# Gate and up expert weights loaded two units at a time, four rows to a partition

**Trace summary.** One profiled execution on the slowest core, in us unless ns is written; L12 is line 12 of the kernel. 1 busy time (PEld: TensorE's weight loads), 2 busy tenths in 40 slices (PEclk: granted clock), 3 DMA queues, 4 the chain that ended last, 5 costly groups with the idle time before them and its releaser, 6 DMA issues.

```text
span 2451.9 us, 40280 instructions
## 1 busy us (share of the span) xinstructions
PE 2371.4 (97%) x13287; PEld 2069.4 (84%) x13287; DVE 1740.1 (71%) x2299; ACT 1429.8 (58%) x1819; POOL 15.8 (1%) x26
## 2 busy tenths in 40 slices
PE   8999896999999999999999999999999999999999
PEld 8989685887888878789999798989898888888887
DVE  5676565988989889757777657777878566666664
ACT  5444343877868778665555545555554465565553
POOL 1000000000000000000000000000000000000000
PEclk9999898999999999999999999999999999999999
DMA  6444453999989999665555665444444655555555
GB/s 210 141 133 149 133 180 114 351 350 313 378 295 374 328 334 371 205 187 167 168 182 169 195 191 165 147 154 154 152 148 143 182 183 179 180 163 181 174 177 163
DMA packets 279402, 506.49 MB, mean 207 GB/s; under 512 B 30976, under 2 KB 37648, under 8 KB 279024
## 3 DMA queue, kind: packets, MB, share of 16 engines
q1 hardware_dynamic: 277904, 499.66, 62.4%
q0 software_dynamic: 1376, 5.24, 0.7%
HBM read 502.55 MB, written 2.10 MB: 206 GB/s over the span
## 4 chain that ended last, share of the span: by engine, by line
PE 85%; DVE 5%; ACT 4%; issue 2%; DVEq 2%; DMA 1%; ACTq 1%; SPq 0%; POOL 0%
PE out_ps L321 75%; PE mix L1400 2%; DVE w_lo L265 2%; ACT w_hi L260 2%; PE mix L963 2%; PE mix L445 1%; PE mix L561 1%; PE mix L995 0%; DVE work L1275 0%; PE out_ps L2175 0%; DVEq L1557 0%; ACTq L1463 0%; PE mix L570 0%; PE mix L1707 0%; PE out_ps L2171 0%
## 5 line engine op out<-in xcount | busy, mean ns | idle before, releaser
L265 DVE TENSOR_TENSOR w_lo<-raw,w_hi 128x1024 fp32r<-128x1024 f32 x756 | 921.0, 1227 | 564.1 <-ACT w_hi L260 539.5
L260 ACT ACTIVATE w_hi<-raw 128x1024 fp32r<-128x1024 f32 x756 | 799.5, 1059 | 740.6 <-PE out_ps L321 694.2
L321 PE MATMUL out_ps<-w_hi,x_hi 128*128 128x512 f32 x1616 | 643.3, 398 | 1.6 <-DVE x_lo L974 1.6
L321 PE MATMUL out_ps<-w_hi,x_lo 128*128 128x512 f32 x1616 | 632.1, 391 | 0.0
L321 PE MATMUL out_ps<-w_lo,x_hi 128*128 128x512 f32 x1616 | 631.4, 391 | 0.0
L321 PE MATMUL out_ps<-x_hi,w_hi 128*128 128x256 f32 x1408 | 406.8, 289 | 10.7 <-ACT work L1187 5.5
L321 PE MATMUL out_ps<-x_lo,w_hi 128*128 128x256 f32 x1408 | 401.2, 285 | 0.0
L321 PE MATMUL out_ps<-x_hi,w_lo 128*128 128x256 f32 x1408 | 401.0, 285 | 0.0
L321 PEld LDWEIGHTS out_ps<-w_hi,x_lo 128*128 128x128 f32 x1616 | 304.5, 188 | 64.9
L321 PEld LDWEIGHTS out_ps<-w_hi,x_hi 128*128 128x128 f32 x1616 | 305.2, 189 | 61.4 <-issue 1.8
L321 PEld LDWEIGHTS out_ps<-w_lo,x_hi 128*128 128x128 f32 x1616 | 305.2, 189 | 59.8
(11 more groups left out here) (364 smaller groups left out, 1939.3 us busy)
## 6 DMA issues: line engine op xcount, KB each, us to landing
raw<-rec_w_in SPq DMA_DIRECT2D x384, 256.0 KB, 2.9
raw<-att_w_in SPq DMA_DIRECT2D x256, 256.0 KB, 2.9
raw<-w_in SPq DMA_DIRECT2D x128, 256.0 KB, 3.0
raw<-w_gate SPq DMA_DIRECT2D x128, 256.0 KB, 4.4
raw<-w_up SPq DMA_DIRECT2D x128, 256.0 KB, 5.0
work<-w_gate SPq DMA_DIRECT2D x128, 256.0 KB, 4.2
work<-w_up SPq DMA_DIRECT2D x128, 256.0 KB, 4.9
raw<-w_down SPq DMA_DIRECT2D x128, 256.0 KB, 4.5
```

Of the source, the lines that this page charges most:

```text
L260: act.activation(w_hi[:, slot], raw_at(rslot), ACT.Copy).then_inc(high_ready, 1)
L265: dve.tensor_tensor(w_lo[:, slot], raw_at(fl.raw_slot(j)), w_hi[:, slot], ALU.subtract).then_inc(low_ready, 1)
L321: mm = pe.matmul(o, lhs, rhs, start=first and q == 0, stop=k == last and q == 2, skip_group_check=by_channel)
```

**Timings so far.**

| | before |
|---|---|
| time, median of 3 (range) | 2463.78 us (2463.51 to 2464.75) |
| the profiled execution: own time | 2453.72 us |
| the profiled execution: span | 2451.9 us |
| mean granted TensorE clock | 0.986 |
| busy: TensorE matmul / weight load | 97% / 84% |
| busy: VectorE / ScalarE | 71% / 58% |
| HBM traffic, mean over the span | 206 GB/s |

**Task.**

```python
def hier_moe(x, w_grp, b_grp, w_exp, b_exp, w_gate, w_up, w_down):
    ...
    combine = jnp.sum(jax.nn.one_hot(eid, N_EXPERTS, dtype=jnp.float32) * top_w[..., None], axis=1)
    hg = jnp.einsum('td,edf->tef', x, w_gate)      # 32 experts, 2048 x 256 each
    hu = jnp.einsum('td,edf->tef', x, w_up)        # 32 experts, 2048 x 256 each
    hid = jax.nn.silu(hg) * hu * combine.astype(x.dtype)[..., None]
    return jnp.einsum('tef,efd->td', hid, w_down)
```

**Patch.** Two gate/up units are loaded together, by four DMAs of 256 KB. Each takes one matrix and one half of the partitions (0 to 63 or 64 to 127), with four neighbouring rows of 256 values to a partition: 4096 contiguous bytes in HBM, which land as 4096 contiguous bytes over two neighbouring raw slots. The raw memory is laid out as pairs of slots for that, so a slot is now two pieces of 512 values with 512 others between them. Both units of a pair have data in every one of the two halves, so ScalarE waits for both slots' semaphores before the first of the two. The load of a pair waits until the second of its slots is free. The tokens are regrouped in steps of four rows in place of two, to match.

```diff
-        raw = sb("raw", [P, RING, UNIT_K, W])
+        raw = sb("raw", [P, RING // 2, UNIT_K, 2, W])
...
-        more_raw = [wk(a, UNIT_K * W).rearrange("p (r n) -> p r n", r=UNIT_K) for a in (9216, 10240, 4096, 5120)]
+        raw_pairs = [raw[:, 0], raw[:, 1]] + [wk(a, 2 * UNIT_K * W).rearrange("p (r s n) -> p r s n", r=UNIT_K, s=2)
+                                              for a in (9216, 4096)]
 
         def raw_at(slot):
-            return raw[:, slot] if slot < RING else more_raw[slot - RING]
+            return raw_pairs[slot // 2][:, :, slot % 2, :]
+
+        def load_pair(sp, fl, j, sources, behind):
+
+            slot = fl.raw_slot(j)
+            sp.wait_ge(low_ready, fl.unit(j + 1) + 1 + RING - behind)
+            for r, src in enumerate(sources):
+                for s in range(2):
+                    half = slice(s * (P // 2), (s + 1) * (P // 2))
+                    sp.dma_start(raw_pairs[slot // 2][half, r], src[half].rearrange("p (s n) -> p s n", s=2)).then_inc(
+                        raw_ready[slot + s], 16)
...
-        def high(act, fl, j):
+        def high(act, fl, j, paired=False):
             slot, rslot = fl.slot(j), fl.raw_slot(j)
             act.wait_ge(raw_ready[rslot], fl.turn(j))
+            if paired and rslot % 2 == 0:
+                act.wait_ge(raw_ready[rslot + 1], fl.turn(j + 1))
...
-            return a.rearrange("p (u c r) -> p u r c", r=UNIT_K, c=P)
+            return a.rearrange("p (u c r) -> p u r c", r=2 * UNIT_K, c=P)
...
-                    for j in range(UNITS):
+                    for j in range(0, UNITS, 2):
...
-                        load_unit(sp, fl, j, [
-                            m[bass.ds(row + j * UNIT_K * P, UNIT_K * P), :].rearrange("(p r) f -> p (r f)", p=P)
+                        load_pair(sp, fl, j, [
+                            m[bass.ds(row + j * UNIT_K * P, 2 * UNIT_K * P), :].rearrange("(p r) f -> p (r f)", p=P)
                             for m in (gates, ups)], behind=DEEP)
```

More of the change, by code:

```diff
@@ L254, in load_chunk, with high_paired, high_paired_until, high_paired_from @@
             fl.next(units)
-        def high(act, fl, j):
+        def high(act, fl, j, paired=False):
             slot, rslot = fl.slot(j), fl.raw_slot(j)
             act.wait_ge(raw_ready[rslot], fl.turn(j))
+            if paired and rslot % 2 == 0:
+                act.wait_ge(raw_ready[rslot + 1], fl.turn(j + 1))
             act.wait_ge(unit_used, fl.unit(j) + 1)
             act.activation(w_hi[:, slot], raw_at(rslot), ACT.Copy).then_inc(high_ready, 1)
+        def high_paired(act, fl, j):
+            high(act, fl, j, True)
+        def high_paired_until(act, fl, j):
+            high(act, fl, j, j < UNITS)
+        def high_paired_from(act, fl, j):
+            high(act, fl, j, j >= UNITS)
         def low(dve, fl, j):
@@ L908, in route_rows @@
             for t in range(NT):
-                m = dve.tensor_tensor(xn[:, t, at_].rearrange("p (u r c) -> p u r c", r=UNIT_K, c=P), by_unit(h[:, t, at_]),
+                m = dve.tensor_tensor(xn[:, t, at_].rearrange("p (u r c) -> p u r c", r=2 * UNIT_K, c=P), by_unit(h[:, t, at_]),
                                       by_unit(gain_row[:, at_]), ALU.mult)
@@ L1057, in down_high @@
                 act.activation(e_hi[:, c * W:(c + 1) * W], chunk_ps(fl)[:, 0, :], ACT.Copy).then_inc(dn_hi, 1)
-            splits(high, act, fl, hooks={3: select_high})
+            splits(high_paired, act, fl, hooks={3: select_high})
             with fl.loop(act, PER_GROUP // 2 - 1, 2 * UNITS, 2) as ep:
                 for s in range(2):
-                    splits(high, act, fl, hooks={0: lambda: silu(ep * 2 + s, s), 4: lambda: hid_high(ep * 2 + s, s)})
+                    splits(high_paired, act, fl, hooks={0: lambda: silu(ep * 2 + s, s), 4: lambda: hid_high(ep * 2 + s, s)})
             for e, s in ((PER_GROUP - 2, 0), (PER_GROUP - 1, 1)):
-                splits(high, act, fl, hooks={0: lambda: silu(e, s), 4: lambda: hid_high(e, s)})
+                splits(high_paired if s == 0 else high_paired_until, act, fl,
+                       hooks={0: lambda: silu(e, s), 4: lambda: hid_high(e, s)})
             row = lambda b: lambda: gather_act(act, i + 1, b)
@@ L1067, in moe_act @@
             splits(high, act, fl, hooks={0: lambda: down_high(1), 3: row(2), 7: row(3)})
-            splits(high, act, fl, hooks={0: lambda: down_high(2)}, hold=1)
+            splits(high_paired_from, act, fl, hooks={0: lambda: down_high(2)}, hold=1)
             down_high(3)
-            splits_held(high, act, fl, 1)
+            splits_held(high_paired_from, act, fl, 1)
         def moe_dve(dve, fl, i):
@@ L1995, in sum_act @@
             for c in range(D // W):
-                splits(high, act, fl, hooks=late_hooks(c, late, {0: head, 1: second}.get(c)),
+                splits(high_paired_from if c == CHUNKS - 1 else high, act, fl, hooks=late_hooks(c, late, {0: head, 1: second}.get(c)),
                        hold=hold if c == D // W - 1 else 0)
```

**Outcome.** Change in run time: +7.4%.

| | before | after |
|---|---|---|
| time, median (range) | 2463.65 us (2446.81 to 2464.75) | 2642.89 us (2640.27 to 2643.42) |
| ratio to before, 95% interval | 1 | 1.0743 (1.0696 to 1.0789) |
| span of the profiled execution | 2451.9 us | 2641.4 us |
| mean granted TensorE clock | 0.986 | 0.981 |
| busy: TensorE matmul / VectorE / ScalarE | 97% / 71% / 58% | 92% / 66% / 54% |

A forecast was written before the change was run, and what follows sets the result against it. TensorE was taken to bound the experts' stage, with nearly no room in the load queue. Slower half-partition loads add 3.5 us an expert, 112 us over 32 experts: 2464 + 112 = 2576 us, range 2456 to 2740 us.

The forecast's parts named there:

- TensorE bounds the stage: Experts' gate/up stage: 48 matmuls take 10.91 us of 11.13 us an expert; the queue already moves 383 GB/s at 104.9% share.
- The later start of a pair's loads: Gate/up loads start up to one unit (1.36 us) later; eight slots give 10.9 us, so that lateness alone should fit.
- A quarter of the rate is lost: Gate/up loads to half the partitions: 287 GB/s, 14.6 us an expert, 3.5 us over 11.13.
- The guess: Gate/up load queue: neighbouring DMAs to opposite halves overlap in part, so about a quarter of the rate is lost.
- the bound of 21.9 us: Gate/up loads, worst case: half of 383 GB/s, 21.9 us an expert; half the rate would cost 345 us.
- The loss counts in full for all 32 experts: Experts' stage: 3.5 us more for each of 32 experts, 112 us in sum.
- the term of 112 us: Experts' stage: predicted total loss over 32 experts at 287 GB/s, added to 2464 us.
- The Trainium skill's 196 GB/s: Gate/up loads: partitions 0 to 63 reach 8 of 16 ports; without overlap 21.4 us an expert, about 2790 us.
- The strongest way to no loss: Gate/up queue still brings 384 GB/s, TensorE stays at 11.13 us an expert, 2462 us; chance of within 0.2% 0.26.

**Why the prediction was right in direction and short in size.**

The main cause of the 179 us: each gate/up load of 256 KB goes to the low or the high 64 partitions, and the full queue then brings 234 GB/s where it brought 383. An expert's 4.19 MB take 17.93 us in place of 11.13, and the load queue takes TensorE's place as the bound. With the same pairs and waits, but every DMA over all 128 partitions, the kernel took 2465.59 us in packets of 2048 bytes and 2465.93 us in packets of 4096; with even and odd partitions in place of low and high ones, nothing else changed, 2472.13 us. With the halves kept and the pieces cut to 2048 bytes it stayed at 2651.01 us, and with the halves kept and HBM read in another order at 2628.16 us.

The forecast was 2576 us, and 2642.89 were measured: the direction was right, the time 67 us short.

Point by point:

- *TensorE bounds the stage and the queue has nearly no room, so faster loads buy nothing and slower ones cost at once.* Right. Packets of 4096 bytes over all partitions changed nothing (ratio 1.0002, 0.998 to 1.0024); a fall of the rate to 234 GB/s made the kernel 7.4% slower.
- *The later start of a pair's loads fits into the ring.* Right: with the pairs and both waits but full-width DMAs the ratio was 1.0014 (0.9997 to 1.003).
- *A quarter of the rate is lost: 287 GB/s, 14.6 us an expert.* This term was too small, by nearly half. The loss was 39%: 234 GB/s and 17.93 us, 6.8 us more an expert and not 3.5. The guess was that neighbouring DMAs to opposite halves overlap to a good part. They overlap little: with the order low, low, high, high in place of low, high, low, high the rate was 222 GB/s and the time 2674.28 us, so each change of half saves only 0.12 us of a pair's 4.5 us. The measured 17.93 us lie about midway between the guess and the bound of 21.9 us (half of 383 GB/s) named beside it.
- *The loss counts in full for all 32 experts.* This was too much by nearly a quarter and worked against the first error. 32 x 6.8 us would be 218 us; the stage grew by 176.5 us. The down weights' loads kept all partitions and had room in the queue: their stretch had run at 321 to 334 GB/s behind TensorE. Once the queue is the bound, a group of eight experts is better estimated by its bytes: 33.6 MB at 234 GB/s are 143 us, and 16.8 MB of down weights at the 383 GB/s that the full-width queue reached 44 us, together 187 us; 190 to 193 us were measured between groups, where it was 147 to 149. By this count, the guessed 287 GB/s would have given 117 + 44 = 161 us a group, and only 12 to 14 us of loss in each, about 52 in all: the term of 112 us would have been wrong for its own rate. With about 52 us in its place the forecast would have been 2516 us, 127 us short; that it came within 67 us is the luck of two errors of opposite sign.
- *The Trainium skill's 196 GB/s for partitions 0 to 63 (page "SBUF — State Buffer", section "Door 1: The DMA port swizzle") without any overlap.* The section also gives about 218 GB/s as what 8 ports approach. With four changes of half in a pair the trace shows 234 and with two 222 GB/s, so a little above it. Where the figures differ the measured ones decide. The rule, that such a load is bound by the half of the ports that it reaches, comes nearer in the rate: by its 218 GB/s an expert takes an estimated 19.2 us, 1.3 us over the measured 17.93, where the guess was 3.3 us under. The sum over 32 experts would have hidden that: it gives 2464 + 32 x 8.1 = 2723 us, an estimate that is 80 us too high, and with 196 GB/s about 2790.
- *The strongest way to no loss: several DMAs of both halves in flight still bring 384 GB/s.* It did not come. With low and high loads issued in turn, landings of 12 us and a share of 103.8%, the queue brought 234 GB/s; several in flight did not make the halves run side by side.

What stays open: how much of the 0.4% (1.0025 to 1.0054) that the even and odd loads cost is SyncE's issuing, which the trace shows on the path but no run took away; what rate those loads would reach with SyncE faster; and what one half alone would bring, since every run changed halves.

**What to carry to other kernels.**

When a transfer is cut in two for the sake of semaphores or slots, cut it in the bytes of a partition or in even and odd partitions, and let each DMA span the whole width; a cut into partitions 0 to 63 and 64 to 127 took 39% of the load rate here, and taking turns between them gave little of it back (234 GB/s, beside an estimate of 212 without turns). Of the two good cuts the even and odd one keeps SyncE longer at issuing, 2.75 us a pair, as long as TensorE has for one. Read a long landing time beside the DMA share: a share near 100% with fewer GB/s means that the packets themselves are slower. Then a deeper ring or an earlier issue should not help, which was not run. Before larger packets are worth the work, look for a wait on a load: here none was on the path, and 4096 bytes in place of 2048 changed nothing.

**What the runs showed of the hardware.**

- The rate depends on which 64 partitions a DMA writes: 372 GB/s at least for even or odd ones, 234 GB/s for the low or high ones, in DMAs of the same size and packets.
- Alternating between the halves at every 256 KB overlaps little: 234 GB/s with four changes of half a pair, 222 GB/s with two.
- Issuing costs more for the half-width DMAs. A gate load took SyncE 0.47 us and an up load 0.54 us to issue, where those over 128 partitions took 0.34 and 0.37 us, and with twice the bytes (512 KB) still 0.34 and 0.38 us. With even and odd partitions this came onto the path: 11.0 us of issuing an expert, 18.9% of the chain of waits from 560 to 700 us. No run explains why it takes longer.
